# A tenth weight block held ahead in the first turn of the second expert layer

### What does this kernel compute?

```python
def expert_choice_moe(h, w_router, w_gate, w_up, w_down):   # h: (1, 256, 1024)
    b, s, d = h.shape
    cap = max(1, CAPACITY_FACTOR * s // N_EXPERTS_2)        # 32 tokens for each of 16 experts
    aff = jax.nn.softmax((h @ w_router).astype(jnp.float32), axis=-1)
    gates, idx = lax.top_k(jnp.swapaxes(aff, 1, 2), cap)
    xg = jax.vmap(lambda hb, ib: hb[ib])(h, idx)
    a = jax.nn.silu(jnp.einsum("becd,edf->becf", xg, w_gate)) * jnp.einsum("becd,edf->becf", xg, w_up)
    yo = jnp.einsum("becf,efd->becd", a, w_down) * gates[..., None].astype(h.dtype)
    return jax.vmap(lambda ib, vb: jnp.zeros((s, d), vb.dtype).at[ib.reshape(-1)].add(vb.reshape(-1, d)))(idx, yo)

# second_block ends with:
#   x = x + memory_cross_attention(...)
#   x = x + expert_choice_moe(rmsnorm(x, norm_moe_g[l]), ...)
#   return rmsnorm(x, norm_final_g)
```

### What does the change do?

The first turn gets a second place that is filled a single time, `parted`, for the block c = 9. It consists of two tiles that don't lie side by side: `buf(8)` for the gate half and `buf(1)` for the up half. Its load waits for the last of the four transposes of h into rows (`gN3`). From c = 10 on the first turn's blocks go through the eight places of the ring, each one block later than before, with the waits on `used_b` moved along; the later turns find the places rotated by one more, and hold eight blocks ahead as before. `gate_and_up` gives the two halves of a place to the load and to the products.

```diff
@@ -392,7 +392,7 @@
         load_a = [sem(f"ring_slot{i}_loaded_a") for i in range(RING)]
         load_b = [sem(f"ring_slot{i}_loaded_b") for i in range(RING)]
         load_x = [sem(f"added_slot{i}_loaded") for i in range(RING2 - RING)]
-        load_once = sem("first_turn_slot_loaded")
+        load_once, load_parted = sem("first_turn_slot_loaded"), sem("first_turn_parted_slot_loaded")
         used_a, used_b = sem("chunks_used_a"), sem("chunks_used_b")
         bank_full = [sem(f"bank{i}_full") for i in range(BANKS + 1)]
         bank_free = [sem(f"bank{i}_free") for i in range(BANKS + 1)]
@@ -466,19 +466,29 @@
         ORDER2 = (0, 1, "first added", "second added", 2, 3, 4, 5)
 
         once = buf(5, SLOT)
-        ONCE = RING2
+        parted = (buf(8), buf(1))
+        ONCE, PARTED = RING2, RING2 + 1
 
         def slot2(c, first):
 
             if first and c == ONCE:
                 return once, load_once, 0
-            j = ORDER2[(c - (not first or c > ONCE)) % RING2]
+            if first and c == PARTED:
+                return None, load_parted, 0
+            j = ORDER2[(c - 2 * (not first or c > PARTED)) % RING2]
             if j == "first added":
                 return added[0], load_x[0], 0
             if j == "second added":
                 return added[1], load_x[1], 0
             s = (NA + NB + j) % RING
             return ring[:, s, :], load_b[s], sum(pieces(CHUNKS_B[m]) for m in range(len(CHUNKS_B)) if SLOT_B[m] % RING == s)
+
+        def gate_and_up(c, first):
+
+            if first and c == PARTED:
+                return parted
+            place = slot2(c, first)[0].rearrange("p (g k) -> p g k", g=2)
+            return place[:, 0], place[:, 1]
 
         def split_views(k, q):
 
@@ -578,10 +588,10 @@
 
                 place, landed, _ = slot2(c, first)
                 if c < 16:
-                    dst = place.rearrange("p (g k) -> p g k", g=2)
+                    dst = gate_and_up(c, first)
                     for g, w in enumerate(("w_exp_gate_2", "w_exp_up_2")):
                         src = a[w][0, i * 4 + (c // 4 + 4 * (not first))].rearrange("(p k) f -> p (k f)", p=P)
-                        sp.dma_start(dst[:, g], src[:, (c % 4) * 2 * FF2:((c % 4) + 1) * 2 * FF2]).then_inc(landed, 16)
+                        sp.dma_start(dst[g], src[:, (c % 4) * 2 * FF2:((c % 4) + 1) * 2 * FF2]).then_inc(landed, 16)
                 else:
                     dst = place.rearrange("p (e f) -> p e f", e=4)
                     for j in range(4):
@@ -591,8 +601,10 @@
             for c in range(24):
                 if c == ONCE:
                     full(sp, "mla3")
-                elif c > ONCE:
-                    sp.wait_ge(used_b, NB + c - RING2 + (c > 2 * RING2))
+                elif c == PARTED:
+                    full(sp, "gN3")
+                elif c > PARTED:
+                    sp.wait_ge(used_b, NB + c - RING2 - 1 + 2 * (c > 2 * RING2 + 1))
                 elif ORDER2[c] in ("first added", "second added"):
                     full(sp, "mO3")
                 else:
@@ -2678,12 +2690,12 @@
                         pe.wait_ge(y21_copied, i + (n + 1))
                     for c in range(4 * e, 4 * e + 4):
                         arrived_moe2(pe, i, c, n)
-                        w = slot2(c, not n)[0].rearrange("p (g k f) -> p g k f", g=2, k=2)
+                        w = [half.rearrange("p (k f) -> p k f", k=2) for half in gate_and_up(c, not n)]
                         for k in range(2):
                             for q in range(4):
                                 kk = 2 * (c % 4) + k
                                 ins = mm(psum[32 * q:32 * q + 32, b, :], xg[:, kk, CAP2 * e:CAP2 * (e + 1)],
-                                         w[:, q // 2, k, (q % 2) * 512:(q % 2 + 1) * 512], start=(kk == 0), stop=(kk == KT - 1))
+                                         w[q // 2][:, k, (q % 2) * 512:(q % 2 + 1) * 512], start=(kk == 0), stop=(kk == KT - 1))
                         ins.then_inc(used_b, 1)
                     pe.wait_ge(gu2_copied, i * 4 + (4 * n + e + 1))
                     if e == 0:
```

### Where does the old version spend its time?

One profiled execution on the slowest core, in us unless ns is written; L12 is line 12 of the kernel. 1 busy time (PEld: TensorE's weight loads), 2 busy tenths in 40 slices (PEclk: granted clock), 3 DMA queues, 4 the chain that ended last, 5 costly groups with the idle time before them and its releaser, 6 DMA issues.

```text
span 1659.6 us, 23159 instructions
## 1 busy us (share of the span) xinstructions
PE 1335.3 (80%) x9160; PEld 858.9 (52%) x9160; DVE 575.2 (35%) x1233; ACT 418.3 (25%) x640; POOL 69.0 (4%) x140
## 2 busy tenths in 40 slices
PE   6899998989986977977989899999775655556556
PEld 5588898754543433533668798999511112112112
DVE  4433676544332322331373575573300001001001
ACT  4334675201111111101063444453210000000002
POOL 3910000000000000000000000000000000000000
PEclk9899999999998988988999999999798878888777
DMA  9977525869999999999954244445799999999995
GB/s 316 285 241 277 190 103 200 350 246 414 382 379 423 397 404 422 404 404 422 366 182 153 102 153 153 153 162 227 312 419 413 420 417 414 421 416 416 422 415 213
DMA packets 126136, 523.10 MB, mean 315 GB/s; under 512 B 12440, under 2 KB 16688, under 8 KB 84592
## 3 DMA queue, kind: packets, MB, share of 16 engines
q1 hardware_dynamic: 121344, 518.68, 79.1%
q0 software_dynamic: 4576, 2.95, 0.8%
q10 hardware_dynamic: 144, 0.44, 0.1%
HBM read 520.96 MB, written 1.06 MB: 315 GB/s over the span
## 4 chain that ended last, share of the span: by engine, by line
PE 54%; DMA 19%; SPq 19%; DVE 4%; issue 3%; ACT 2%; DVEq 0%; ACTq 0%; PEldq 0%
PE psum L1885 19%; DMA ring<-in_w_up_e_dram 10%; SPq L584 10%; PE psum L2268 9%; SPq L588 8%; PE psum L2241 4%; DMA ring<-in_w_exp_up_dram 3%; PE psum L2313 3%; PE psum L1898 2%; DMA ring<-in_w_mem_kv_dram 2%; DMA ring<-in_w_exp_down_dram 2%; DVE ring_r L1051 2%; PE psum L2230 1%; PE psum L2549 1%; PE psum L2097 1%
## 5 line engine op out<-in xcount | busy, mean ns | idle before, releaser
L1885 PE MATMUL psum<-arena_r,ring_r 128*128 128x256 f32 x2784 | 348.0, 285 | 24.0 <-DVE arena_r L1096 6.4
L1885 PEld LDWEIGHTS psum<-arena_r,ring_r 128*128 128x128 f32 x2784 | 337.8, 192 | 35.5 <-issue 14.9
L2268 PE MATMUL psum<-ring,arena 128*32 128x512 f32 (+1 forms) x1152 | 188.8, 639 | 68.5 <-DMA ring<-in_w_up_e_dram 67.7
L1051 DVE TENSOR_TENSOR ring_r<-ring,ring_r 128x1024 fp32r<-128x1024 f32 x156 | 181.6, 1220 | 143.7 <-ACT ring_r L682 142.8
L682 ACT ACTIVATE ring_r<-ring 128x1024 fp32r<-128x1024 f32 x156 | 153.0, 1049 | 75.4 <-DMA ring<-in_w_in_dram 33.0
L2685 PE MATMUL psum<-ring,arena 128*32 128x512 f32 x752 | 114.5, 749 | 65.8 <-DMA ring<-in_w_exp_up_dram 63.5
L2268 PEld LDWEIGHTS psum<-ring,arena 128*32 128x32 f32 (+1 forms) x1152 | 56.7, 128 | 183.7 <-issue 122.3
L2703 PE MATMUL psum<-ring,arena 128*32 128x512 f32 x384 | 66.5, 827 | 49.5 <-DMA ring<-in_w_exp_down_dram 46.5
L2685 PEld LDWEIGHTS psum<-ring,arena 128*32 128x32 f32 x752 | 23.8, 124 | 148.5 <-DMA ring<-in_w_exp_up_dram 100.3
L2313 PE MATMUL psum<-ring,arena 128*32 128x512 f32 (+1 forms) x576 | 92.9, 609 | 3.2 <-DVE arena L1470 2.2
L1829 DVE TENSOR_TENSOR arena<-arena,psum 128x256 f32<-128x256 f32 x16 | 6.7, 421 | 254.3 <-ACT arena L1009 254.3
(11 more groups left out here) (403 smaller groups left out, 1367.7 us busy)
## 6 DMA issues: line engine op xcount, KB each, us to landing
ring<-in_w_gate_e_dram SPq DMA_DIRECT2D x64, 1024.0 KB, 12.7
ring<-in_w_up_e_dram SPq DMA_DIRECT2D x64, 1024.0 KB, 14.8
ring<-in_w_down_e_dram SPq DMA_DIRECT2D x64, 1024.0 KB, 16.3
ring<-in_w_exp_down_dram SPq DMA_DIRECT2D x96, 512.0 KB, 15.5
ring<-in_w_exp_gate_dram SPq DMA_DIRECT2D x47, 1024.0 KB, 25.9
ring<-in_w_exp_up_dram SPq DMA_DIRECT2D x47, 1024.0 KB, 26.3
ring<-in_w_in_dram SPq DMA_DIRECT2D x20, 2048.0 KB, 9.0
ring<-in_w_ada_dram SPq DMA_DIRECT2D x12, 2048.0 KB, 13.2
```

The costliest lines, as they stand in the source:

```text
L1051: V.tensor_tensor(lo, whole, hi.bitcast(F32), ALU.subtract).then_inc(w_low, 1)
L1885: ins = product(lambda a_, b_, k, first, last: mm(ps[:, t * T:(t + 1) * T], a_[:, k, c], b_[:, k, :], start=first, stop=last), w, x, arriving)
L2268: ins = mm(psum[c, 5, :], xg1[:, k, P * j + width * b:P * j + width * (b + 1)], gate[e][:, :, k, :], start=(k == 0), stop=(k == KT - 1))
```

### What were the times without the change?

| what | value |
|---|---|
| median of 3 runs | 1658.27 us (1657.46 to 1659.21) |
| the profiled execution | 1661.43 us, its span 1659.6 us |
| TensorE busy, whole span | 1335.3 us, 80% |
| DMA moved, mean over the span | 523.10 MB, 315 GB/s |
| loads of gate and up for this layer | 47 + 47 profiled issues of 1024 KB |
| loads of down for this layer | 96 profiled issues of 512 KB on the page's row |
| TensorE idle before the gate and up products (L2685) | 65.8 us, 63.5 us of it until a load |
| TensorE idle before the down products (L2703) | 49.5 us, 46.5 us of it until a load |

### Did it help?

About level: a run takes 0.43% less time than it did.

The changed kernel takes 1651.64 us, the median of 5 executions (1649.67 to 1654.21), against 1659.21 us of the kernel before (5 executions, 1657.46 to 1659.84). The ratio is 0.9957, 95% interval 0.9943 to 0.9972: 0.43% faster, 7.6 us. The profiled executions have spans of 1659.6 us before and 1652.3 us after, 7.3 us apart; with 1661.43 and 1654.21 us both are above their medians, by about as much.

The account below looks back on a forecast made before the run. The prediction took weight transfers to bound the kernel from 1200 us to the tail; one block's transfer moved into idle queue time gave 1658.3 - 5.0 = 1653.3 us, range 1651.6 to 1655.0.

Parts of the forecast that it names:

- The hole: DMA queue between the ninth block's issue and the first used block: about 8.6 of the 10 us from 1190 us idle.
- When the place comes free: The tenth block's new place is free once h is transposed into rows, at about 1174.9 us, before the queue runs dry.
- The worth of a block: Moving the tenth block's 2.097 MB into the idle stretch at 416 GB/s takes 5.0 us off the end.
- The tail: After the last load: 13.03 us of TensorE work at granted clock 0.77, with no term in the sum.
- a way to a slower kernel: After the last load, a granted clock of 0.50 would make the work 20.1 us, the time 1660.3 us; slower: chance 0.04.

### Why the prediction held in its mechanism and fell short in its size

**Main cause.** The kernel fell from 1659.21 to 1651.64 us, and about 5 of these 7.6 us are one block's transfer. The block that is loaded ahead moves into a stretch in which the DMA queue stood empty, and the second expert layer behind that stretch is bound by the transfers to its last load. From the issue that the first used block releases to the landing of the last load, the profiles show 440.90 and 441.0 us without the change, 435.90 and 435.88 us with it. With the new place kept and its block issued only when the first block was used, it was 440.82 us, and the kernel took 1657.28 us, not distinguishable from the kernel before (ratio 0.9981 to 1.0007). With half the block early (and with extra products on TensorE) it was 438.41 us, halfway. Each megabyte loaded in the empty stretch was worth its transfer time. The rest, by the medians 2.3 to 2.6 us, is a shorter tail behind the last load, at a higher granted clock of TensorE.

**The hole: right.** The prediction read an idle queue of about 8.6 us between the ninth block and the first use. In the 8 us ahead of the issue that the first use releases, DMA had a share of 0.64 after the change and 0.02 with the block issued late; 262 GB/s over 8 us are 2.10 MB, the size of the block. About 2.9 of these 8 us are still empty.

**When the place comes free: right.** The place for the tenth block was put as free at about 1174.9 us; the issue came at 1175.50 us, in a profile in which the ninth block's issue too was 0.55 us later (1172.42 for 1171.87 us), and 22.5 us ahead of the next one.

**The worth of a block: right.** 2.097 MB at 416 GB/s were forecast as 5.0 us, and the stretch from the first release to the last landing became 5.00 us shorter. The Trainium skill, "DMA: Bandwidth & Descriptors", section "Where 436 GB/s comes from", puts the ceiling of the fabric on the way into SBUF at 435 GB/s. The trace agrees: from 1200 to 1620 us the loads ran below that, at 409 to 427 GB/s, with the DMA engines at a share of 1.0. By that figure of the Trainium skill, "DMA: Bandwidth & Descriptors", an estimate is that a block moves in 4.8 us at best, so that a faster transfer had some 0.2 us a block to offer. The earlier one gave 5.0 us.

**The tail: wrong.** The prediction took the time behind the last load as unchanged, since its products are the same, and named its clock only as a way to a slower kernel. It shrank by 2.86 us in the profiles (20.85 to 17.99 us). Two groups of products carry it: those of the last block of down weights took 3.02 us before and 1.97 after, the first part of the scatter (the products that add the experts' rows back to their tokens) 5.61 and 3.72 us. In the first 8 us of the tail TensorE was granted 0.57 of its clock before and 1.00 after. The missing term of the sum is thus up to -2.9 us. With it the sum is 1658.3 - 5.0 - 2.9 = 1650.4 us, or 1651.3 us from the 1659.21 us of the longer series of the kernel before.

The median of 1651.64 us lies inside the stated range by 0.04 us, while the executions go from 1649.67 to 1654.21 us. That the range held was luck: the sum had one term too few.

That the clock is a cause of its own was shown by keeping TensorE busy: with extra products behind the down blocks, both kernels ran the first 8 us of the tail at 1.00, and the whole tail in 18.07 us without and 18.01 us with the change. The kernel before went from 1659.10 to 1656.76 us by these products alone (ratio 0.9978 to 0.9996), 2.3 us, and the changed one took 1652.06 us with them, 4.7 us less, near the 5.0 of the transfers.

**What stays open.** Why the changed kernel reaches its tail at the higher clock is not settled. It was expected to be chance from one execution to the next, but two profiles of each kernel gave the same tails (20.85 and 20.8 us without the change, 17.99 and 18.04 us with it), and the extra products, which shortened the tail of the kernel before, brought the changed kernel nothing (1652.06 us). In one pair of profiles the products of the last blocks of down weights show the same series (3.64, 3.64, 1.92 us), with one block more behind it in the kernel before, which fits an end that has moved one step along a repeating pattern. In the first profile of the changed kernel, though, blocks of 3.54 and 1.92 us alternated, and the kernel with its block issued late, whose transfers were as before, had a tail of 19.73 us, between the two: its last block was slow (3.57 us), the first part of its scatter fast (3.72 us). No run moved the end of the loads and nothing else, so this is a reading of a few profiles, not shown.

### What carries over to other kernels?

Where a queue is full to the end, look for the stretch in which it ran dry ahead of that, and price what would move into it: a block that fitted gained its transfer time of 5.0 us, with or without extra work on TensorE, and half a block (tried with the extra work) gained 2.4 us. That a block larger than the stretch would gain the stretch alone is what the same argument says; no run tried it.

Check such a change between two events that frame the stage (here the first issue that a used block releases, and the landing of the last load) and not by the span alone: over all profiles this piece held to within 0.2 us for a given number of bytes loaded ahead, while the time up to it varied by almost 6 us (1192.55 to 1198.41). And price the tail behind the last load at both clock levels: here the same tail took 18.0 or 20.9 us, more than half of what the transfer was worth.

### What did the hardware show that was not expected?

The same 8 products of a block of down weights (16 records in the trace) took 1.92 us or 3.64 us in one and the same turn, as the granted clock went between its two levels of 2.4 and 1.2 GHz. Between the blocks of the last turn TensorE waited for loads. In the profiles without extra products, behind every fast block and the 3.1 to 3.2 us of idle time after it came a slow one, or one that fell to the lower clock on its way (2.9 to 3.6 us). Fast ones came only behind slow ones, with 1.4 to 1.6 us of idle time between, and so did some slow ones. While DMA set the pace this cost nothing: from the first release to the last landing the kernel before took 440.90 us, and 440.85 us with the extra products that kept the clock up. Only where the lower clock met the tail did it cost, up to 2.9 us.

Eight extra products per block, whose results nothing uses, kept the clock up through the last turn's down blocks: from 1605 us on all those seen took 1.89 to 1.93 us, and the tail 18.0 to 18.1 us. The Trainium skill, "TensorE: Matmul & The Clock Gate", section "HAM oscillation — how this bites in real kernels", describes this swing for a kernel whose products per tile are shorter than its wait for the next load. The trace agrees: at the full clock 1.92 us of products stood against some 3.2 us of waiting, and adding work took the kernel before from 1659.10 to 1656.76 us.
